# Convolution module: two of eight channel chunks of the depthwise taps move to ScalarE (products) and GpSimd (sums)

## What was changed

The eight chunks are shared out anew. Chunks 0 and 1: ScalarE multiplies the shifted row by the tap's weight into one of four buffers (`term`), and GpSimd adds it to `y`; tap 0 is written to `y` by ScalarE with the bias. Chunks 2 to 5: VectorE, twelve taps in each round of the projection from chunk 4 on. Chunks 6 and 7: TensorE. ScalarE issues four of the lent products behind each sigmoid and four behind each split of a value slab from chunk 2 on, and the remaining ones between the diagonals.

```diff
--- before.py
+++ after.py
@@ -2158,9 +2158,12 @@
 
 
     LEFT = CW - 1
-    ON_DVE = 5
-    ON_PE = KC - ON_DVE
+    ON_POOL, ON_DVE = 2, 4
+    ON_PE = KC - ON_POOL - ON_DVE
+    PE_FIRST = KC - ON_PE
     GATE, VALUE = 0, 1
+    MADE = 4
+    lent = [(c, j) for j in range(CW) for c in range(ON_POOL)]
     with Stage(nc, "convin") as t:
         w = a["w_pw1"]
         slab = k.ring
@@ -2175,6 +2178,7 @@
         tails = t.sb("tails", [P, KC, TS, LEFT])
         prod = t.sb("prod", [P, KC, TS, CW])
         diag = t.sb("diag", [P, 2, ON_PE, P])
+        term = t.sb("term", [P, MADE, TP])
         landed = [t.sem(f"landed{b}") for b in range(2)]
         old_landed = t.sem("old_landed")
         rhs_high = t.sem("rhs_high")
@@ -2185,7 +2189,9 @@
         sig = t.sem("sig")
         cleared = t.sem("cleared")
         glu = t.sem("glu")
-        done = [t.sem(f"done{c}") for c in range(ON_DVE)]
+        done = [t.sem(f"done{c}") for c in range(ON_POOL + ON_DVE)]
+        begun = t.sem("begun")
+        term_ready = t.sem("term_ready")
         tails_ready = t.sem("tails_ready")
         link = t.sem("link")
         stored = t.sem("stored")
@@ -2210,6 +2216,16 @@
                 sp.wait_ge(tails_ready, 1)
                 sp.dma_start(a["new_conv_s"], tails[:]).then_inc(stored, 16)
                 sp.wait_ge(stored, 32)
+
+            @block.gpsimd
+            def _(pool):
+                pool.wait_ge(begun, ON_POOL)
+                for n, (c, j) in enumerate(lent[ON_POOL:]):
+                    o = y[:, c, 0:TP]
+                    pool.wait_ge(term_ready, n + 1)
+                    if j > 1:
+                        pool.wait_ge(done[c], j - 1)
+                    pool.tensor_tensor(o, o, term[:, n % MADE], ALU.add).then_inc(done[c], 1)
 
             @block.tensor
             def _(pe):
@@ -2234,7 +2250,7 @@
                 for j in range(CW):
                     for n in range(ON_PE):
                         pe.wait_ge(diag_ready, ON_PE * j + n + 1)
-                        pe.matmul(k.ps[:, n, :], diag[:, j % 2, n], ext[:, ON_DVE + n, j:j + TP], start=(j == 0), stop=(j == CW - 1)
+                        pe.matmul(k.ps[:, n, :], diag[:, j % 2, n], ext[:, PE_FIRST + n, j:j + TP], start=(j == 0), stop=(j == CW - 1)
                                   ).then_inc(diag_used, 1)
 
             @block.scalar
@@ -2249,13 +2265,30 @@
                     for n in range(ON_PE):
                         if j > 1:
                             act.wait_ge(diag_used, ON_PE * (j - 2) + n + 1)
-                        act.activation(diag[:, j % 2, n], k.ident[:], ACT.Copy, scale=k.col("w_dw", (ON_DVE + n) * CW + j)
+                        act.activation(diag[:, j % 2, n], k.ident[:], ACT.Copy, scale=k.col("w_dw", (PE_FIRST + n) * CW + j)
                                        ).then_inc(diag_ready, 1)
+
+                def lend(n):
+
+                    c, j = lent[n]
+                    act.wait_ge(glu, c + 1)
+                    if j == 0:
+                        act.activation(y[:, c, 0:TP], ext[:, c, 0:TP], ACT.Identity, bias=k.col("b_dw", c),
+                                       scale=k.col("w_dw", c * CW)).then_inc(begun, 1)
+                    else:
+                        m = n - ON_POOL
+                        if m >= MADE:
+                            before, tap_of = lent[n - MADE]
+                            act.wait_ge(done[before], tap_of)
+                        act.activation(term[:, m % MADE], ext[:, c, j:j + TP], ACT.Copy, scale=k.col("w_dw", c * CW + j)
+                                       ).then_inc(term_ready, 1)
 
                 high(0, 0)
                 for n in range(KC):
                     act.activation(rhs_h[:, n, :, 0:TH], halves(k.x[:, n]), ACT.Copy).then_inc(rhs_high, 1)
                 high(0, 1)
+                at = 0
+                act.wait_ge(cleared, 1)
                 for c in range(KC):
                     if c + 1 < KC:
                         high(c + 1, GATE)
@@ -2264,13 +2297,23 @@
                     if c >= 2:
                         act.wait_ge(glu, c - 1)
                     act.activation(halves(gate[:, c % 2]), banks(c, GATE), ACT.Sigmoid, bias=k.col("b_pw1", KC + c)).then_inc(sig, 1)
+                    share = 0 if c < 2 else 4
+                    for n in range(at, at + share):
+                        lend(n)
+                    at += share
                     if c + 1 < KC:
                         high(c + 1, VALUE)
+                    for n in range(at, at + share):
+                        lend(n)
+                    at += share
                 for j in range(CW):
                     diagonals(j)
+                    if at < len(lent):
+                        lend(at)
+                        at += 1
                 act.wait_ge(diag_used, ON_PE * CW)
                 for n in range(ON_PE):
-                    act.activation(y[:, ON_DVE + n, 0:TP], k.ps[:, n, :], ACT.Identity, bias=k.col("b_dw", ON_DVE + n))
+                    act.activation(y[:, PE_FIRST + n, 0:TP], k.ps[:, n, :], ACT.Identity, bias=k.col("b_dw", PE_FIRST + n))
 
             @block.vector
             def _(v):
@@ -2318,12 +2361,12 @@
                                     ).then_inc(rhs_split, 1)
                 low(0, 1)
                 v.memset(ext[:, :, 0:LEFT], 0.0).then_inc(cleared, 1)
-                taps = [(c, j) for pair in ((0, 1), (2, 3), (4,)) for j in range(CW) for c in pair]
+                taps = [(c, j) for pair in ((2, 3), (4, 5)) for j in range(CW) for c in pair]
                 at = 0
                 for c in range(KC):
                     if c + 1 < KC:
                         low(c + 1, GATE)
-                    share = 0 if c < 2 else 5
+                    share = 0 if c < 4 else 6
                     for n in range(at, at + share):
                         tap(*taps[n])
                     at += share
```

## The computation

```python
def conv_module(x, buf, w_pw1, b_pw1, w_dw, b_dw, ln_g, ln_b, w_pw2, b_pw2):
    B = x.shape[0]
    h = x @ w_pw1 + b_pw1
    u = h[..., :CONV_DIM] * jax.nn.sigmoid(h[..., CONV_DIM:])
    if buf is None:
        buf = jnp.zeros((B, CONV_WIDTH - 1, CONV_DIM), u.dtype)
    ext = jnp.concatenate([buf.astype(u.dtype), u], axis=1)
    y = lax.conv_general_dilated(ext, w_dw[:, None, :].astype(u.dtype), (1,), 'VALID',
                                 dimension_numbers=('NWC', 'WIO', 'NWC'),
                                 feature_group_count=CONV_DIM) + b_dw
    y = jax.nn.silu(layer_norm(y, ln_g, ln_b))
    return y @ w_pw2 + b_pw2, ext[:, ext.shape[1] - (CONV_WIDTH - 1):]
```

## The kernel as it stood

| | |
|---|---|
| time, median of 3 runs | 4104.84 us (4101.99 to 4111.02) |
| span of the profiled execution | 4100.5 us |
| TensorE matmul busy | 3892.5 us (95%) |
| VectorE busy | 2723.9 us (66%) |
| ScalarE busy | 1169.2 us (29%) |
| GpSimd busy | 597.0 us (15%) |
| projection of the convolution module | about 2180 to 2280 us of the span |
| taps behind the projection | about 2280 to 2360 us of the span |

### One profiled run, no edit

The page is one execution under the profiler, slowest core; times in us unless marked ns, Lnnn a source line. Parts: engine busy times, 40 slices in busy tenths (PEclk is TensorE's granted clock), DMA queues, the critical chain, the costliest instruction groups (busy, mean ns, idle before and its releaser), DMA issues. The chain is left out here.

```text
span 4100.5 us, 73515 instructions
## 1 busy us (share of the span) xinstructions
PE 3892.5 (95%) x26757; PEld 3653.1 (89%) x26757; DVE 2723.9 (66%) x4932; ACT 1169.2 (29%) x1573; POOL 597.0 (15%) x591
## 2 busy tenths in 40 slices
PE   8878879999999999999998977999999999999998
PEld 8764779999999998999988577999999999899997
DVE  3633367877776337877776946787777624788887
ACT  2211232233333322222213433233333322222222
POOL 0002000000000015444420000000000003544441
PEclk9978899999999999999998998999999999999999
DMA  3146323335455659988962013333554566999984
GB/s 115 47 163 239 116 96 103 119 129 188 146 168 174 195 170 258 267 259 253 265 179 86 18 52 106 103 124 137 175 169 155 172 204 191 265 264 254 269 264 128
DMA packets 297808, 695.32 MB, mean 170 GB/s; under 512 B 44033, under 2 KB 136322, under 8 KB 297282
## 3 DMA queue, kind: packets, MB, share of 16 engines
q1 hardware_dynamic: 255682, 596.88, 45.4%
q0 software_dynamic: 41984, 96.63, 8.8%
HBM read 559.66 MB, written 133.14 MB: 169 GB/s over the span
## 5 line engine op out<-in xcount | busy, mean ns | idle before, releaser
L1699 PE MATMUL ps<-peer_x_then_r_xh,experts_ul 128*128 128x260 f32 x4096 | 1164.9, 284 | 0.0
L1700 PE MATMUL ps<-experts_over_x_xl,experts_uh 128*128 128x260 f32 x4096 | 1154.8, 282 | 0.0
L1701 PE MATMUL ps<-peer_x_then_r_xh,experts_uh 128*128 128x260 f32 x4096 | 1153.6, 282 | 0.0
L1901 DVE TENSOR_TENSOR experts_ul<-experts_u,experts_uh 128x1024 fp32r<-128x1024 f32 x512 | 626.7, 1224 | 575.2 <-ACT experts_uh L1798 572.8
L1798 ACT ACTIVATE experts_uh<-experts_u 128x1024 fp32r<-128x1024 f32 x512 | 540.9, 1057 | 972.1 <-PE ps L1765 612.9
L1699 PEld LDWEIGHTS ps<-peer_x_then_r_xh,experts_ul 128*128 128x128 f32 x4096 | 771.8, 188 | 0.0
L1701 PEld LDWEIGHTS ps<-peer_x_then_r_xh,experts_uh 128*128 128x128 f32 x4096 | 770.0, 188 | 0.0
L1700 PEld LDWEIGHTS ps<-experts_over_x_xl,experts_uh 128*128 128x128 f32 x4096 | 769.8, 188 | 0.0
L1763 PE MATMUL ps<-experts_over_a_ah,experts_ul 128*128 128x448 f32 x2048 | 751.8, 367 | 7.9 <-DVE experts_over_a_al L2097 7.9
L1764 PE MATMUL ps<-experts_over_a_al,experts_uh 128*128 128x448 f32 x2048 | 751.0, 367 | 0.0
L1765 PE MATMUL ps<-experts_over_a_ah,experts_uh 128*128 128x448 f32 x2048 | 750.9, 367 | 0.0
(11 more groups left out here) (365 smaller groups left out, 5031.9 us busy)
## 6 DMA issues: line engine op xcount, KB each, us to landing
experts_u<-peer_u SPq DMA_DIRECT2D x256, 512.0 KB, 3.5
experts_u<-peer_v SPq DMA_DIRECT2D x256, 512.0 KB, 5.2
hidden<-experts_act SPq DMA_DIRECT2D x256, 260.0 KB, 2.1
gates<-experts_over_b_g SPq DMA_DIRECT2D x112, 512.0 KB, 2.9
experts_act<-hidden SPq DMA_DIRECT2D x256, 224.0 KB, 6.4
experts_over_b_g<-gates SPq DMA_DIRECT2D x64, 512.0 KB, 6.8
experts_over_b_g<-gates SPq DMA_DIRECT2D x64, 384.0 KB, 5.4
mla_ct<-cache POOLq DMA_DIRECT2D x64, 320.0 KB, 6.9
```

Source lines behind the costliest of these rows:

```text
L1699: pe.matmul(o, ul[:, b % 4, c], xh[:, c, h, 0:TH], start=(c == 0), stop=False)
L1700: pe.matmul(o, uh[:, b % 4, c], xl[:, c, h, 0:TH], start=False, stop=False)
L1701: mm = pe.matmul(o, uh[:, b % 4, c], xh[:, c, h, 0:TH], start=False, stop=(c == KC - 1))
L1901: v.tensor_tensor(ul[:, b % 4], u[:, b % 2], uh[:, b % 4].bitcast(F32), ALU.subtract).then_inc(split_done, 1)
```

## Forecast, written ahead of the run

The convolution module was taken as bound by VectorE's last tap and TensorE's tap matmuls, both ending near 2359 before the layer norm. A likeliest loss of some 20 us from partial exclusion gave 4125 us, range 4081 to 4143.

## Timing with the edit

The edit cost 0.65% of the run time.

| | before | after |
|---|---|---|
| time, median | 4101.95 us (6 runs, 4097.25 to 4111.02) | 4124.72 us (6 runs, 4112.68 to 4142.78) |
| ratio to before | | 1.0065 (95% interval 1.0043 to 1.0086) |
| span of the profiled execution | 4100.5 us | 4141.2 us |
| VectorE busy | 2723.9 us | 2748.1 us |
| GpSimd busy | 597.0 us | 698.9 us |

The change makes the kernel slower: 22.8 us lie between the medians (a quotient of 1.0056), and the ratio on record is 1.0065. The profiled execution after is 18 us above the median of its kernel, so the spans are not subtracted. The module is measured inside each trace instead, from the first gated chunk to the layer norm's first subtraction on VectorE (line 375): before from 2201.13 to 2368.15, 167.0 us.

The account below looks back on a forecast made before the run.

Parts of the forecast that it names:

- Without disturbance the module would gain 21 us: Convolution module: TensorE would end near 2333 and VectorE near 2338, gaining 21 us if GpSimd keeps up and disturbs nobody.
- The two engines' times add up if they exclude each other: Convolution module from about 2240: VectorE's taps, splits, gates and sample work plus 44 remaining GpSimd sums, near 150 us.
- A sum costs 1.0 to 1.2 us: GpSimd: each of 60 added 128x512 sums, reading two operands, estimated at 1.0 to 1.2 us.
- Full exclusion: VectorE and GpSimd in the convolution module never overlap: the end is near 2390, 30 us late.
- partial exclusion: GpSimd holds the operand path for only part of each sum: some 20 us lost, likeliest case, 4125 us.
- Strongest way to the other side: VectorE and GpSimd overlap freely, the module ends at 2338, the kernel takes 4084 us; chance of faster 0.29.

## Review

### Why the prediction was right

Predicted were 4125 us, 20 us above the kernel before, and slower with a chance of 0.58; measured were 4124.72 us, 22.8 us above it, and a ratio of 1.0065 (1.0043 to 1.0086).

The main cause: a VectorE instruction that reads two operands from SBUF and a GpSimd instruction that reads SBUF largely exclude each other. A tap on VectorE (both inputs in SBUF) takes 0.66 us alone, and 1.5 to 1.7 us beside a GpSimd sum; a sum takes 1.27 us alone, and 1.71 us in the median beside taps. With only the sums left out, the convolution module took 147.5 us from its first gated chunk to the layer norm, against 188.9 with them and 167.0 before the change. So in the module the new allotment gains 19.5 us, and the exclusion takes 41.4. These are single executions; between the medians of all runs it is 11.8 and 34.6 us, and where the difference goes was not found.

Point by point:

- *Without disturbance the module would gain 21 us.* Right in the module: 19.5 us without the sums. The whole kernel without them took 4087.80 us, 11.8 us less than before (ratio 0.9969, interval 0.9952 to 0.9986).
- *The two engines' times add up if they exclude each other.* Right in kind. With VectorE's running sums held in PSUM, so that a tap reads one operand from SBUF, and no work moved between engines, taps beside sums took 0.66 us again and the module 160.6 us. In two kernels of another order that differ in one line, running sums in SBUF or in PSUM, the module took 207.9 and 153.8 us. With GpSimd writing 1,300 columns in place of each sum, 1.22 us long and reading nothing, the taps ran at full speed as well and the module took 150.5 us; ScalarE's queue had the same waits there, so that queue was not the cause. With a copy of one operand in place of the sum, each copy still cost some 0.4 us. The Trainium skill (SBUF — State Buffer, Who interferes with whom) states that a VectorE instruction with two SBUF inputs contends with a GpSimd instruction that reads SBUF and not with one that only writes; the runs with PSUM sums, with writes alone and with copies agree.
- *A sum costs 1.0 to 1.2 us.* Slightly low: 1.27 us alone. With VectorE's 120 multiply-adds left out, sums that met no VectorE work took 1.27 us, so GpSimd itself was not the trouble.
- *Full exclusion would lose 30 us, partial exclusion some 20 us, the likeliest case.* The module lost 21.9 us. That the overlap is partial is right: where they alternate, one sum and one tap together take 1.71 us, where 1.27 + 0.66 would be 1.93. Each such sum adds about 1.05 us to VectorE's work. That the 20 us fit so well is in part luck: the share was guessed, not derived, the price of a sum was set a little too low, and two items that were left out worked in opposite directions: the eight small products of the sample tokens took 11.29 in place of 2.70 us, for each waited through most of a sum, and VectorE's last 60 taps ran free because GpSimd was done by then.
- *Not in the prediction:* VectorE's low parts of the weight slabs (the splits, 1.45 us each in place of 1.22), delayed behind slow taps, held up the projection: the last gated chunk came 100.1 us after the first, in place of 78.1. That is a form of the loss, not its cause. With all lent work moved behind the projection, the projection was back at 78.1 us and the module took 205.3 us, 16 more than with the change.
- *Strongest way to the other side, free overlap at 4084 us.* It did not come. The kernel without sums, which nothing disturbs, took 4087.80 us, so the number was about right for that case.

The idea can be made to pay. With VectorE's running sums in two PSUM banks, its taps started two rounds earlier, the sample work last, and TensorE's first diagonals made ahead of the last lent products, the kernel took 4071.60 us (ratio 0.9943, 0.9925 to 0.9962, to the kernel before) with all the sums still on GpSimd. Most of that is where the running sums stand: without the early diagonals the same order took 4087.36 us (0.997, 0.9952 to 0.9988), and with running sums in SBUF besides 4140.81 us (1.0091, 1.0059 to 1.0124).

Open: what part of a sum's 1.27 us leaves the operand path free (about 0.2 us by the pair's cycle of 1.71) was not taken apart. What decides whether a sum that arrives during a run of taps gets in after the tap at work or waits for the end of the run stays open: the traces have both.

### What to carry to other kernels

Before work is moved from VectorE to GpSimd, look at where the operands of VectorE's concurrent instructions stand: if two come from SBUF and GpSimd reads SBUF as well, the engines' times nearly add up (here 1.05 us of VectorE's time per 128x512 sum, more than the 0.66 us that a tap itself takes there). Moving VectorE's accumulator to PSUM lifts this at no cost per multiply-add (0.66 us either way), if two banks can be kept free for it. Small VectorE instructions suffer most, since each can wait through most of a GpSimd instruction (0.34 us became 1.41); put them where GpSimd is idle, and keep whatever feeds the next engine (here the diagonals) ahead of optional work in an in-order queue.

### What the runs showed of the hardware that was not expected

- A GpSimd sum can wait for a whole run of taps. A GpSimd sum that arrived while VectorE ran 58 taps back to back took 34.58 us, until the run was over, and VectorE was not slowed at all (0.66 us per tap); in the kernel with the change one sum took 7.76 us, to the end of a run of 12 taps. Others that also arrived in the midst of a run got in after the tap then at work, and from there the two alternated, 1.7 us for a tap and a sum: at 2275.50 in the kernel with the change, and at 2271.94 with all sums behind the projection. So arriving late is not by itself what makes a sum wait.
- A VectorE multiply-add of 128x512 with its accumulator in PSUM runs at the rate of one with all operands in SBUF: 58 in 38.27 us, against 60 in 39.83 us, 0.66 us each.
- A VectorE tensor_scalar of 128x512 from SBUF to SBUF took 0.50 us alone and 1.47 us in the mean of two beside GpSimd memsets, which read nothing; the multiply-adds beside the same memsets were not slowed.
- A VectorE product of 248 columns, 0.34 us alone, took 1.41 us beside sums.
